# Plain float32 in 32-token groups for the 96-row stages of a decoder trunk, and another order of its projection blocks

## The edit

The order of the projection blocks becomes v1 gv u q2 k1 v2 q1 k2 q0 k0 v0. Only the chunks of the layer-0 projection are still split. Every later matmul that worked on 96 rows is done in plain float32 from the chunk as loaded: three groups of 32 tokens are the stationary operand, and four quarters of the weight columns go to four column groups of TensorE, so that row 32j + i of the result holds token i of a group and quarter j of the columns. The residual `x_rows`, the scales `rstd` and the transposed tiles take that layout; sums over a token's channels are added over the four quarters by a matmul with `quad`. Per-token scales are now applied by one instruction for each of the three groups. The buffers of raw weights are arranged anew: the memory of the splits (`w_raw`, six buffers) serves right after the last projection blocks, and `RING` and `EXTRA` slots are reused after the matmuls, not after a split.

```diff
-BLOCKS = [("v", 1), ("v", 2), ("gv", 0), ("u", 0), ("k", 1), ("q", 1), ("k", 2), ("q", 2), ("k", 0), ("q", 0), ("v", 0)]
+BLOCKS = [("v", 1), ("gv", 0), ("u", 0), ("q", 2), ("k", 1), ("v", 2), ("q", 1), ("k", 2), ("q", 0), ("k", 0), ("v", 0)]
...
+    if c < N_RING + 2 * SPLITS:
+        return S_RAW + c - N_RING
+    if c < N_RING + 2 * SPLITS + EXTRA:
+        return S_EXTRA + EXTRA_ORDER[c - N_RING - 2 * SPLITS]
+    return raw_slot(c - N_LATE)
...
+            def groups(bank, x, w, n, first, last, which=range(GROUPS)):
+
+                for g in which:
+                    at = n * (g - which[0])
+                    for j in range(4):
+                        ins = pe.matmul(ps[SLOT * j:SLOT * j + SLOT, bank, at:at + n], x[:, SLOT * g:SLOT * g + SLOT],
+                                        w[:, n * j:n * j + n], start=first and g == which[0], stop=last,
+                                        skip_group_check=True)
+                return ins
...
+            def row_half(bank, x, c, i, n, first, last):
+
+                w = row_weights(c, i, n)
+                for g in range(GROUPS):
+                    for j in range(4):
+                        wj = w[:, P * j:P * j + P] if len(w.shape) == 2 else w[:, j // 2, P * (j % 2):P * (j % 2) + P]
+                        ins = pe.matmul(ps[SLOT * j:SLOT * j + SLOT, bank, P * g:P * g + P], x[:, SLOT * g:SLOT * g + SLOT],
+                                        wj, start=first and g == 0, stop=last, skip_group_check=True)
+                return ins
...
-                    ins = passes(ps[0:Q, banks[n], :], x_hi[:, k, :], x_lo[:, k, :], *parts(c, i, D, n * W, W), first, last)
+                    ins = row_half(banks[n], x[:, k, :], c, i, n, first, False)
...
-                    split_ready(c)
+                    pe.wait_ge(*raw_ready(c))
                     for k in range(kc):
                         kk = kc * i + k
-                        pe.wait_ge(xTl, KD * which + kk + 1)
-                        last = passes(ps[0:Q, bank, 0:n], xT_hi[:, kk, :], xT_lo[:, kk, :], *parts(c, k, n), kk == 0,
-                                      kk == KD - 1)
+                        if after_x is not None:
+                            pe.wait_ge(xT_ready, 2 * after_x + kk // 4 + 1)
+                        last = groups(bank, x_turned[:, kk, :], raw(c)[:, k * n:k * n + n], n // 4, kk == 0, kk == KD - 1,
+                                      which)
...
-                    last = pe.matmul(ps[0:Q, 3, :], xgf[:, i, k, :], w[:, k, :], start=(i == 0 and k == 0),
-                                     stop=(i == 1 and k == 3))
...
-                    last = both_halves(0, xgf[:, i, k, HALO:Q], [w[:, k, 0, :], w[:, k, 1, :]], i == 0 and k == 0,
-                                       i == 1 and k == 3, 2 * P)
...
+            for i in range(5):
+                block_rows([C_CD + 2 * i, C_CD + 2 * i + 1], W, i % 4, {2: turn_c, 4: turn_y}.get(i), 1 if i == 0 else None,
+                           range(1, GROUPS) if i == 4 else range(GROUPS)).then_inc(cd_done, 1)
...
+            def row_totals(which):
+
+                pe.wait_ge(ss_ready, which + 1)
+                pe.wait_ge(quad_ready, 1)
+                pe.matmul(ps[:, 7, 0:GROUPS], quad[:], ssum[:, GROUPS * which:GROUPS * (which + 1)], start=True, stop=True)\
+                    .then_inc(row_sums, 1)
...
-                split_lo(C_F0_UP[j][-1] + 3)
-            for c in range(C_D0, C_CD - 2):
-                split_lo(c + 3)
```

More of the change, by code:

```diff
@@ L45 @@
 SLOT = 32
+GROUPS = Q // SLOT
 N0 = 256
@@ L127, with split_in @@
 N_RING = C_OUT + 2 + RING
[L130 to L141, removed]
+S_RAW, S_EXTRA, S_SPARE = RING, RING + 2 * SPLITS, RING + 2 * SPLITS + EXTRA
+SLOTS = S_SPARE + len(SPARE)
+N_LATE = RING + 2 * SPLITS + EXTRA
+EXTRA_ORDER = [2, 3, 0, 1, 4, 5, 6]
 def raw_slot(c):
     if c in SPARE:
-        return SLOTS - 1 - len(SPARE) + SPARE[c]
-    if c == ONCE:
-        return SLOTS - 1
+        return S_SPARE + SPARE[c]
     if c < N_RING:
[L151 to L154, removed]
+        return (c - len(SPARE) * (c > max(SPARE))) % RING
+    if c < N_RING + 2 * SPLITS:
[3 more added lines that the diff above has]
+    return raw_slot(c - N_LATE)
+def split_in(slot):
+    return C_OUT - SPLITS + (slot - S_RAW) // 2
 def slot_use(c):
@@ L270, in build @@
             p_raw = alloc(head, "p_raw", [P, CHUNK])
-            cat_hi = alloc(head, "cat_hi", [P, KD, Q], F32R)
-            cat_lo = alloc(head, "cat_lo", [P, KD, Q], F32R)
+            cat = alloc(head, "cat", [P, KD, Q])
             qkg = alloc(head, "qkg", [P, 6, 16])
@@ L279, in build @@
             extra = alloc(late, "extra", [P, EXTRA, CHUNK])
[L280 to L287, removed]
+            taps_pool = alloc(late, "taps_pool", [P, 2, OWN // 2, C_TAPS])
+            hT = alloc(late, "hT", [P, NF, Q])
+            x_turned = alloc(late, "x_turned", [P, KD, Q])
             sil = alloc(late, "sil", [P, 2, W])
@@ L291, in build @@
             avg, pair = mats[:, 0, :], mats[:, 1, :]
[L292 to L306, removed]
+            cT = alloc(late, "cT", [P, 4, Q])
+            yT = alloc(late, "yT", [P, 4, Q])
+            c_acc = alloc(late, "c_acc", [P, 4, OWN])
+            c_sq = alloc(late, "c_sq", [P, 4, OWN])
+            d_acc = alloc(late, "d_acc", [P, 4, OWN])
+            d_tap = alloc(late, "d_tap", [P, 4, OWN])
+            taps_dve = alloc(late, "taps_dve", [P, OWN, C_TAPS])
+            x3 = alloc(late, "x3", [P, W])
+            ccat = alloc(late, "ccat", [P, KD, OWN])
+        with ExitStack() as last:
+            alloc(last, "extra_last", [P, EXTRA, CHUNK])
+            alloc(last, "taps_last", [P, 2, OWN // 2, C_TAPS])
+            x3T = alloc(last, "x3T", [P, 4, 2, OWN])
+            h1T = alloc(last, "h1T", [P, NF // 2, P])
+        with ExitStack() as end:
+            alloc(end, "extra_end", [P, EXTRA, CHUNK])
+            y_out = alloc(end, "y_out", [P, W])
         ps = ctx.enter_context(nc.psum_tensor("ps", [P, 8, W], F32))
@@ L471, in chunk @@
                 old = before_in_slot(c)
-                if old is not None and old < SPLIT_CHUNKS:
+                s = raw_slot(c)
+                if old is not None and old < C_OUT:
                     sp.wait_ge(w_lo_ready, split_count(old))
@@ L479, in chunk @@
                     sp.wait_ge(*used(2 * BLOCKS.index(("k", 2)) + 1))
[L480 to L486, removed]
+                elif S_RAW <= s < S_EXTRA:
+                    sp.wait_ge(*used(split_in(s)))
+                elif s in (S_EXTRA + 2, S_EXTRA):
+                    sp.wait_ge(*used(C_OUT - 1))
+                    sp.wait_ge(*used(C_OUT + (s == S_EXTRA)))
+                elif s in (S_EXTRA + 4, S_EXTRA + 5):
+                    sp.wait_ge(scores_done, HEADS // 2 * (s - S_EXTRA - 3))
+                elif s == S_EXTRA + 6:
                     sp.wait_ge(pv_done, HEADS)
-                elif LATE <= c < LATE + 2 * SPLITS:
-                    sp.wait_ge(*used(freed_by(c)))
                 n = chunk_size(c)
@@ L513, in _ @@
             load(qkg[:], qkg_d, qkg_loaded)
-            load(xnat[0:Q, :], xres_d, xres_loaded)
+            for j in range(4):
+                js = slice(SLOT * j, SLOT * j + SLOT)
+                for n in range(2):
+                    at = n * W + j * P
+                    load(x_rows[js, n], xres_d[:, at:at + P].rearrange("(s i) c -> i s c", i=SLOT), xres_loaded)
+                load(halo_rows[js], vecs_d[0:SLOT, V_HALO:V_HALO + 2], halo_loaded)
             for c in range(4, N_CHUNKS):
@@ L596, in split_hi @@
             def split_hi(c):
-                n = chunk_size(c)
-                at = 0
                 act.wait_ge(*raw_ready(c))
[L600 to L604, removed]
                 if c >= SPLITS:
                     act.wait_ge(*used(c - SPLITS))
-                z, cut = columns(c, at, n)
+                z, cut = columns(c, 0, CHUNK)
                 act.activation(cut(w_hi), z, ACT.Copy).then_inc(hi_ready, 1)
@@ L724, in _, with scaled @@
+                ins.then_inc(ss_ready, 1)
+            def scaled(dst, bank, n, function, rstd_at, signal, groups=range(GROUPS)):
+                for g in groups:
+                    at = n * (g - groups[0])
+                    ins = act.activation(dst[:, at:at + n], ps[:, bank, at:at + n], function,
+                                         scale=rstd[:, rstd_at + g:rstd_at + g + 1])
+                ins.then_inc(signal, 1)
+            sums_of_squares(0)
             act.wait_ge(rows_done, 2)
@@ L725, in _ @@
             act.dma_start(mats[:], mats_d[:, 1:3, :]).then_inc(mats_loaded, 16)
-            def silu(j, n):
+            act.wait_ge(norm_ready, 1)
+            for j, n in enumerate(F0_BLOCKS):
                 act.wait_ge(gate_done, j + 1)
-                act.wait_ge(norm_ready, 1)
                 if j >= 2:
                     act.wait_ge(h_ready, j - 1)
```

(123 more changed lines are left out.)

262 lines of the change are left out of this document (87 added, 175 removed).

## What the kernel has to compute

```python
def layer0(x):
    proj = rms_norm(x, g) @ w_in                 # 1024 x (1024 + 9 * 512)
    u, v = split(gelu(proj[..., :1024]))
    a = u * (causal(sgu_w) @ layer_norm(v) + sgu_bias)
    for g in range(3):                           # q, k, v of 8 heads x 64, dilation 1, 4, 16
        q, k = rope(rms_norm(q_g)), rope(rms_norm(k_g))
        o[g], lse[g] = attention(q, k, v_g)
    b = sum(softmax(lse)[g] * o[g] for g in range(3))
    x = x + concat([a, b]) @ w_out               # 1024 x 1024
    return x + swiglu(rms_norm(x, g2))           # 1024 x 2816 twice, 2816 x 1024

def layer1(x):
    lin, gate, gb, gc, hv = split(rms_norm(x, g) @ w_in)     # 1024 x (5 * 512)
    c = silu(layer_norm(conv31(lin * sigmoid(gate)) + bias))
    d = gb * conv3(gc * hv)
    x = x + concat([c, d]) @ w_out
    return x + swiglu(rms_norm(x, g2))
```

## Where the time went without the edit

| what | value |
|---|---|
| time, median of 3 | 430.68 us (429.2 to 436.11) |
| profiled execution: time, span of the slowest core | 427.34 us, 425.4 us |
| TensorE busy | 401.6 us (94%), 2119 records |
| VectorE, ScalarE, GpSimd busy | 267.8 us, 193.8 us, 81.6 us |
| weights and other data read | 115.25 MB, mean 272 GB/s over the span |
| chain that ended last | PE 66%, DVE 25% (of it `w_lo` 11%), POOL 4%, DMA 2%, ACT 2% |

### Profiler output for the unedited kernel

One profiled execution on the slowest core, in us unless ns is written; L12 is line 12 of the kernel. 1 busy time (PEld: TensorE's weight loads), 2 busy tenths in 40 slices (PEclk: granted clock), 3 DMA queues, 4 the chain that ended last, 5 costly groups with the idle time before them and its releaser, 6 DMA issues.

```text
span 425.4 us, 5435 instructions; the slowest of 8 cores (416.7 to 425.4 us)
## 1 busy us (share of the span) xinstructions
PE 401.6 (94%) x2119; PEld 288.1 (68%) x2119; DVE 267.8 (63%) x439; ACT 193.8 (46%) x196; POOL 81.6 (19%) x89
## 2 busy tenths in 40 slices
PE   4999999999899897899989999999989979999997
PEld 4999997998799675667756777786656546333432
DVE  1676224899976999544479988898889783200000
ACT  3583345516224654357467877776666112101100
POOL 1004000166554656500000000000000780000000
PEclk8898999999899998899999999999999997999999
DMA  6999955741411899299759999999999999999994
GB/s 136 289 310 354 324 223 198 252 144 35 163 55 47 250 323 367 82 306 337 252 199 315 307 335 344 343 347 347 347 345 334 312 337 352 346 344 346 347 326 176
DMA packets 21161, 115.87 MB, mean 272 GB/s; under 512 B 2288, under 2 KB 5200, under 8 KB 8976
## 3 DMA queue, kind: packets, MB, share of 16 engines
q1 hardware_dynamic: 20848, 115.13, 80.8%
q10 hardware_dynamic: 288, 0.39, 0.4%
HBM read 115.25 MB, written 0.26 MB: 272 GB/s over the span
## 4 chain that ended last, share of the span: by engine, by line
PE 66%; DVE 25%; POOL 4%; DMA 2%; ACT 2%; issue 1%; SPq 0%; DVEq 0%; POOLq 0%; ACTq 0%
PE ps L1090 16%; PE ps L808 14%; PE ps L809 13%; PE ps L810 13%; DVE w_lo L1255 11%; PE ps L824 3%; POOL taps_pool L579 2%; DMA ring<-w_all 2%; DVE kn L1276 2%; ACT w_hi L608 1%; DVE st_m L1269 1%; PE ps L924 1%; PE ps L928 1%; PE ps L937 1%; DVE c_acc L1482 1%
## 5 line engine op out<-in xcount | busy, mean ns | idle before, releaser
L1255 DVE TENSOR_TENSOR w_lo<-ring,w_hi 128x2048 fp32r<-128x2048 f32 (+1 forms) x43 | 96.1, 2251 | 35.4 <-ACT w_hi L608 35.4
L608 ACT ACTIVATE w_hi<-ring 128x2048 fp32r<-128x2048 f32 (+1 forms) x43 | 80.5, 1874 | 31.5 <-PE ps L810 31.5
L808 PE MATMUL ps<-w_hi,xg 128*128 128x512 f32 (+1 forms) x204 | 85.6, 420 | 5.7 <-DVE w_lo L1255 5.7
L809 PE MATMUL ps<-w_hi,xg 128*128 128x512 f32 (+1 forms) x204 | 82.9, 406 | 0.0
L810 PE MATMUL ps<-w_lo,xg 128*128 128x512 f32 (+1 forms) x204 | 82.8, 406 | 0.0
L808 PEld LDWEIGHTS ps<-w_hi,xg 128*128 128x128 f32 (+1 forms) x204 | 52.8, 259 | 11.5 <-issue 6.7
L810 PEld LDWEIGHTS ps<-w_lo,xg 128*128 128x128 f32 (+1 forms) x204 | 52.7, 258 | 5.5
L809 PEld LDWEIGHTS ps<-w_hi,xg 128*128 128x128 f32 (+1 forms) x204 | 53.0, 260 | 5.0
L808 PE MATMUL ps<-w_hi,xT_hi 128*96 128x512 f32 (+1 forms) x120 | 46.3, 386 | 4.5 <-DVE w_lo L1255 3.2
L809 PE MATMUL ps<-w_hi,xT_lo 128*96 128x512 f32 (+1 forms) x120 | 45.4, 379 | 0.0
L810 PE MATMUL ps<-w_lo,xT_hi 128*96 128x512 f32 (+1 forms) x120 | 45.2, 377 | 0.0
(11 more groups left out here) (199 smaller groups left out, 552.4 us busy)
## 6 DMA issues: line engine op xcount, KB each, us to landing
ring<-w_all SPq DMA_DIRECT2D x56, 1024.0 KB, 11.3
extra<-w_all SPq DMA_DIRECT2D x31, 1024.0 KB, 11.0
w_raw<-w_all SPq DMA_DIRECT2D x6, 1024.0 KB, 19.8
ring<-w_all SPq DMA_DIRECT2D x6, 768.0 KB, 18.9
xT<-xT_d SPq DMA_DIRECT2D x8, 256.0 KB, 9.9
ring<-w_all SPq DMA_DIRECT2D x8, 256.0 KB, 10.2
xg_raw<-w_all SPq DMA_DIRECT2D x2, 1024.0 KB, 8.7
extra<-w_all SPq DMA_DIRECT2D x2, 768.0 KB, 18.0
```

The source lines that it names most:

```text
L608: act.activation(cut(w_hi), z, ACT.Copy).then_inc(hi_ready, 1)
L808: pe.matmul(o, x_hi, hi, start=first, stop=False)
L809: pe.matmul(o, x_lo, hi, start=False, stop=False)
L1255: v.tensor_tensor(cut(w_lo), z, cut(w_hi).bitcast(F32), ALU.subtract).then_inc(w_lo_ready, 1)
```

## A guess before measuring

TensorE was taken as the bound from the attention's output projection to the end of the layer-1 input projection, and in the last layer. Gains of 3 + 2 + 4 + 4, about 13 us off 430.7, gave 418 us, range 405 to 441.

## Timing with the edit

The edit cost 16.8% of the run time.

The changed kernel takes 500.62 us (median of 4, 498.84 to 502.87) where the kernel before takes 432.58 us beside it (429.2 to 436.11): 1.168 times as long, 95% interval 1.156 to 1.180. The profiled execution took 501.23 us, with a span of 499.0 us.

A forecast was written before the change was run, and what follows sets the result against it.

The forecast's parts named there:

- I expect about 0.67 us in a long run: Attention's output projection to layer-1 input projection: twelve small matmuls replace three passes of 0.69 us a unit, 3 us less.
- The path to the other side: Small matmuls keep the attention bursts' 0.86 us over 170 units: 29 us more, less 10, about 450 us; slower 0.20.
- Fetching many more instructions: One possible reason for small matmuls staying at 0.86 us a unit: the larger number of instructions limits TensorE; about 450 us.
- the loads of small operands: Other possible reason for small matmuls staying at 0.86 us a unit: loading 32-column operands limits TensorE; about 450 us.
- Splits and VectorE: Around the two norms, removing high and low weight parts ends TensorE idling of 1.9 and 2.5 us: 4 us less.
- The groups as arithmetic: Twelve plain float32 matmuls in four column groups replace three passes on some 170 units: 3 us less in all.
- The plain block of 96 rows: The one block already plain without groups falls from about 0.87 to 0.67 us a unit: 2 us less.
- The order of the blocks: Light projection blocks between heavy ones fill TensorE's 2.8 us of idle in 100 to 150 us: 3 to 4 us less.
- More buffers: Six more buffers open for weights before the attention, so transfers, near full in the second half, should follow; no separate size.

## Afterwards

### Why the prediction was wrong

The forecast was 418 us with a range of 405 to 441; the kernel took 500.6 us.

**The main cause.** The change multiplies TensorE's instructions, and they arrive too slowly while the weights stream. One row tile by 512 weight columns, a unit, took three loads and three matmuls; now it takes twelve small float32 matmuls, 24 records and 24 loads. Instructions come in packets of 16,384 bytes, 256 of them, by a DMA queue, while the weights fill the DMA engines: 28 packets in the 158.2 us between the first and the last residual addition of layer 0, 5.65 us for what TensorE can run in 3.70 us. It then stands still, and each of the 13 pauses of over 1 us there ended 1.3 to 1.6 us after a packet had landed. From the first SwiGLU to the first convolution product the kernel lost 60.0 us: 44.0 us of pauses and 20.2 us of longer work at a mean clock of 0.88, which fell to 0.50 after many pauses, less 4.1 us of old waits. With the columns of every small matmul cut to a quarter and the instructions kept, the kernel still took 496.4 us beside 451.0 us of the kernel before on that chip; with the weights' traffic cut to a quarter from the 46th of 108 chunks on and every matmul kept whole, it took 453.0 us beside the same 451.0 us. With the weights' traffic kept and one wide float32 matmul a unit, two records in place of 24, TensorE never stood without a releaser between the residual additions, and the kernel took 474.4 us beside 451.0 us. So arithmetic sets the smaller part of the loss, and it takes both many instructions and the weights' heavy traffic to bring the pauses. Where that traffic delays a packet, whose own transfer had a median of 0.93 us with the heavy and 0.96 us with the light traffic, is not shown. The Trainium skill, "Runtime: NRT & Kernel Launch", section "Instruction fetch mechanics", has the engine's instruction memory refilled in blocks of 16 KiB, 256 instructions, by a DMA queue of the engine's own; the 16,384-byte packets agree. It also calls the cost of such a boundary "mostly hidden"; here the measurement decides otherwise, with a pause of 2.77 us after one run of 128 pairs.

**The step that failed: "I expect about 0.67 us in a long run", for one unit, 3 us less in all.** The price of a unit of work was taken from short bursts, the eight small matmuls of one attention head (0.57 us), and from two column groups in the last SwiGLU. Both are nearly right about the array: at the full clock, 128 records took 3.70 us, 0.69 us for 24. But the array was not what had to be priced. The first SwiGLU holds 132 such units (88 of gate and up, 44 of down), and its stretch between the residual additions took 158.2 us, 1.20 us a unit, against 100.7 us or 0.76 before. A burst of 16 records shows nothing of what the 3908 records of the long stretch need from the fetch.

**The path to the other side was named and priced too low.** "Fetching many more instructions" stood beside the loads of small operands as the way to 450 us, with 0.86 us a unit as its price. That price came from a burst too, and its 450 us lay outside the stated range, though slower had a chance of 0.20. The loads are not the reason: with light traffic the same loads kept up. The figures that would have shown the danger were in the page before: 17 instruction packets for 2119 records and as many loads, on DMA engines that were full in the second half. The changed kernel needed 49.

**Splits and VectorE.** The forecast took 4 us from the waits for splits around the two norms. The splits are gone, and TensorE no longer waits for VectorE there: it stood 4.1 us in all in this stretch before. What that was worth by itself nothing measured; the pauses for instructions, 44.0 us, lie in the same stretch.

**The groups as arithmetic.** Forecast 3 us less. With the weights' traffic cut to a quarter the first SwiGLU took 118.1 us, 111.3 us of them busy, where the three passes took 111.2 us, 109.0 us busy, on the same chip at nearly the same clock (0.86 and 0.84). At the full clock a unit is 0.69 us either way, three matmuls that start 0.23 us apart or 24 records 28.9 ns apart. So even with instructions in time no gain shows. The plain block of 96 rows was priced at 2 us of gain; nothing measured it alone.

**The order of the blocks.** Forecast 3 to 4 us less, from a stretch that had only 2.8 us of TensorE's idle time in it. Alone it gave 453.4 us beside 451.0 us. In the changed kernel on the first chip the first scores came at 176.83 instead of 183.19 us, 3.5 us of it because TensorE's first matmul started earlier, but the first residual addition only 1.2 us earlier (213.4 and 214.6): the output projection between them is made of small matmuls too and has pauses of its own, one of 2.91 us.

**More buffers.** Six buffers that open earlier were to let the transfers follow. Nothing measured them alone. In the slow stretch the transfers waited for TensorE, 135.0 us for the matmuls of the 96-row blocks alone, and TensorE waited for no transfer, so there was nothing for them to gain there.

**The last SwiGLU.** Its code is the same; on the profiled core it took 11.7 us longer at a granted clock of 0.81, where it had 0.99 before. On another chip the changed kernel ran it as fast as the kernel before, 15.60 us for the same 72 records; on yet another, the kernel before with only its block order changed took 18.90 us for them at 0.82. So the lower clock needs no small matmuls before it. Why it came on the first chip is not settled.

### What to carry to other kernels

Price a change that cuts matmuls smaller by instructions as well as by columns: packets of 256 instructions, counted in the row of the instruction queue, against the time that TensorE takes for them, and with the DMA load of that stage. Pauses of one engine without a releaser at equal counts of instructions, 128 pairs here, point to a starved fetch. Two tests tell: shrink each instruction's work and see that most of the time stays, and thin the other traffic and see the pauses go. A kernel that streams weights at the DMA engines' limit has the least room for more instructions; fewer and wider ones did better than the small ones here, though they used more of the array (1.05 times the kernel before, against 1.15 to 1.17).

### What the runs showed of the hardware that was not expected

- One instruction packet of 16,384 bytes came every 5.65 us on average with whole weights streaming (73.5% of the DMA engines' time in that stretch), every 5.2 us when the matmuls had a quarter of their columns and TensorE waited for nearly every packet, and every 4.2 us at 28.1%, when it hardly had to pause.
- After a packet had landed TensorE took another 1.3 to 1.6 us to resume, in all 13 pauses of over 1 us between the residual additions. The packet's own transfer had a median of 0.93 us there, and of 0.96 us with the weights' traffic cut to a quarter.
- After a pause of 2.77 us the granted clock was 0.50, 1.2 GHz, from 343 to 345 us and full again by 347 us. The Trainium skill, "TensorE: Matmul & The Clock Gate", part on the clock gate, says that idleness brings the lower clock and activity releases it; these rows agree. After another pause of 2.77 us, which began at 234.82 us, the clock stayed at 1.00.
- Four column groups of 32 columns each stream side by side: 28.9 ns a record of 128 float32 columns at the full clock (3.70 us for 128 records), and 15.2 ns (1.94 us for 128) with 32 columns where the mean clock was 0.51.
- The level between: from 425 us to the end cores 4 and 5 had a granted clock of 0.81, while cores 6 and 7 of the same die had 0.99 and 0.97.
